# Two buffers for the mixed rows of a chunked scan, an earlier place for the mixing, earlier factor loads, and a reordered second tile in the output phases

**Profiler page.** The page is one execution under the profiler, slowest core; times in us unless marked ns, Lnnn a source line. Parts: engine busy times, 40 slices in busy tenths (PEclk is TensorE's granted clock), DMA queues, the critical chain, the costliest instruction groups (busy, mean ns, idle before and its releaser), DMA issues. The chain is left out here.

```text
span 1707.6 us, 45060 instructions; the slowest of 8 cores (1678.9 to 1707.6 us)
## 1 busy us (share of the span) xinstructions
PE 1428.7 (84%) x19096; PEld 1059.2 (62%) x19096; DVE 1105.5 (65%) x1963; ACT 866.9 (51%) x1710; POOL 414.8 (24%) x312
## 2 busy tenths in 40 slices
PE   4999999999489598888888888977775798688778
PEld 3666666666346477777776767766764455566545
DVE  5888888776685677777777777555646433346543
ACT  5777777665552454545454445433433333546433
POOL 1111111110045433333333434133301233000011
PEclk8999999999789699999999999976987899699789
DMA  7254444365963522232222222335245711822251
GB/s 211 107 199 151 150 151 150 134 235 185 278 207 125 150 77 76 77 91 86 77 77 77 76 77 89 76 100 156 76 137 196 237 62 46 237 83 87 71 171 43
DMA packets 132959, 217.25 MB, mean 127 GB/s; under 512 B 53740, under 2 KB 55564, under 8 KB 132760
## 3 DMA queue, kind: packets, MB, share of 16 engines
q1 hardware_dynamic: 132760, 214.39, 39.9%
HBM read 152.48 MB, written 61.88 MB: 126 GB/s over the span
## 5 line engine op out<-in xcount | busy, mean ns | idle before, releaser
L1711 ACT CAST a_tu<-a_pm 128x512 f16<-128x512 f32 (+1 forms) x198 | 114.9, 580 | 242.7 <-PE a_pu L1496 237.7
L1810 POOL TENSOR_TENSOR a_sc<-a_sc,masks 128x512 f32<-128x512 f32 (+1 forms) x68 | 95.4, 1404 | 331.9 <-DVE a_sc L1869 331.9
L1920 DVE TENSOR_TENSOR a_mp<-a_pm,masks 128x512 f16<-128x512 f32 (+1 forms) x198 | 127.4, 669 | 70.9 <-PE a_pm L1482 70.8
L1869 DVE TENSOR_TENSOR a_sc<-a_psc,masks 128x512 f32<-128x512 f32 (+1 forms) x130 | 80.5, 661 | 128.5 <-PE a_psc L1461 93.8
L666 POOL TENSOR_TENSOR a_rn<-a_clip,a_minus_half 128x8 f32<-128x8 f32 x34 | 55.7, 1637 | 384.0 <-DVE a_clip L730 384.0
L828 PE MATMUL a_pk<-a_wk,a_mix_high 128*128 128x512 f32 x256 | 147.1, 575 | 0.1
L1494 PE MATMUL a_pm<-a_tu,a_mp 128*128 128x64 f16 (+1 forms) x1584 | 123.7, 197 | 23.4 <-DVE a_mp L1920 21.9
L1494 PEld LDWEIGHTS a_pm<-a_tu,a_mp 128*128 128x128 f16 (+1 forms) x1584 | 103.3, 100 | 62.4 <-DVE a_mp L1920 36.5
L1637 PE MATMUL a_pch<-wv,a_mix_high 128*128 128x512 f32 x208 | 122.0, 586 | 0.8 <-issue 0.8
L1496 PE MATMUL a_pu<-a_mp,a_tu 128*128 128x64 f16 (+1 forms) x1584 | 122.2, 196 | 0.0
L1711 ACT CAST a_tu<-a_pu 128x512 f16<-128x512 f32 (+1 forms) x198 | 116.6, 589 | 0.0
(11 more groups left out here) (458 smaller groups left out, 4252.1 us busy)
## 6 DMA issues: line engine op xcount, KB each, us to landing
factors<-a_stage SPq DMA_DIRECT2D x110, 256.0 KB, 2.4
a_wr<-in_a_w_in SPq DMA_DIRECT2D x8, 2048.0 KB, 9.9
a_xs<-in_x_tiles SPq DMA_DIRECT2D x20, 516.0 KB, 4.3
tok_k<-a_kh SPq DMA_DIRECT2D x34, 256.0 KB, 3.4
tok_b<-a_bh SPq DMA_DIRECT2D x34, 256.0 KB, 3.8
early_fac_a<-factors SPq DMA_DIRECT2D x17, 512.0 KB, 4.4
early_fac_sb<-factors SPq DMA_DIRECT2D x17, 512.0 KB, 4.4
early_fac_k<-factors SPq DMA_DIRECT2D x17, 512.0 KB, 5.4
```

Of the source, the lines that this page charges most:

```text
L1711: last = nc.scalar.copy(half_cols(tu[t % 2][0:w, group[g], i, 0:w], b, i), src)
L1810: nc.gpsimd.tensor_tensor(a, a, m["ident"][0:w, 0:w].unsqueeze(1).to_broadcast([w, 4, w]), ALU.subtract).then_inc(nega_ready, 1)
L1869: nc.vector.tensor_tensor(sc[0:w, 0:2 + t % 2:1 + t % 2, 4 * q + e:4 * q + 4:2, 0:w], score_bank(t, q)[e][0:w, :].rearrange("p (i k c) -> ...
L1920: nc.vector.tensor_tensor(half_cols(mp[l][0:w, group[g], 0:w], b, 1), pm[g][0:w, 0:HH * w // 2].rearrange("p (h n c) -> p h n c", h=HH, c= ...
```

**Timings so far.**

| | us |
|---|---|
| median of 3 runs (lowest, highest) | 1706.08 (1705.1, 1711.25) |
| the profiled execution, its own time | 1709.45 |
| its span on the slowest core (core 4) | 1707.6 |
| spans of the 8 cores | 1678.9 to 1707.6 |

**Task.**

```python
xv = x + (xprev - x) * mu[2]                      # mixed rows
v = xv @ w_in[2]                                  # values
def step(S, inp):                                 # the scan, over all rows
    r_t, w_t, k_t, v_t, kk_t, a_t = inp
    sa = einsum('bhvk,bhk->bhv', S, -kk_t)
    S = S * w_t + sa[..., None] * (kk_t * a_t) + v_t[..., None] * k_t
    return S, einsum('bhvk,bhk->bhv', S, r_t)
# both layers, after the mixer's output o (gated):
z = layer_norm(ALPHA * x + o @ w_out, ln_g, ln_b)
x = z + sigmoid(z @ ple_w_gate) * (p @ ple_w_proj)
# between the layers: the shared keys and values
k, v = layer_norm(x, kv_ln_g, kv_ln_b) @ w_kv
```

**Modification.** In the scan the mixed rows and their parts get two buffers, by the parity of the tile. GpSimd forms the difference between the second and third of its four subtractions of the next tile's blocks, VectorE mixes four of eight blocks after level 3 and four after level 4, and ScalarE splits the result ahead of its copies of x at the end of the levels. The queue asks for factors b and k of a used tile once the score products of the tile before are taken, and for r after the output of the tile before, both ahead of the wait for the state product and of the token data; only the first used tile (the sample) keeps the old place, though its three loads have the new waits. The weight pieces that w_out is loaded through now lie in the two mixing buffers and not in three buffers of their own. In the output phases y's parts of the second tile are taken between the residual sum and the norm statistics of the first, the second y is loaded ahead of the gate weights (layer 0), and the gain and bias of the last tile's norms are applied on VectorE and not on GpSimd.

```diff
--- before.py
+++ after.py
@@ -1207,16 +1207,16 @@
         x_rows = early.x_rows
         place = nc.sbuf_base
         fac_kr = sb("fac_kr", [P, NB, P])
-        mix_high = nc.alloc_sbuf_tensor_at("a3_mix_high", [P, NB, P], FP22, offset=place)
-        place = nc.sbuf_base
-        mix = sb("mix", [P, NB, P])
-        mix_low = nc.alloc_sbuf_tensor_at("a3_mix_low", [P, NB, P], FP22, offset=place)
-        mix_rough = sb("mix_rough", [P, NB, P], BF16)
+        mix_high = [nc.alloc_sbuf_tensor_at("a3_mix_high0", [P, NB, P], FP22, offset=place), sb("mix_high1", [P, NB, P], FP22)]
+        mix, mix_low = [], []
+        for i in range(2):
+            place = nc.sbuf_base
+            mix.append(sb(f"mix{i}", [P, NB, P]))
+            mix_low.append(nc.alloc_sbuf_tensor_at(f"a3_mix_low{i}", [P, NB, P], FP22, offset=place))
+        mix_rough = [sb(f"mix_rough{i}", [P, NB, P], BF16) for i in range(2)]
         st_sample = x_rows[:, :, 0:HD]
         f, s1, s2 = sb("f", [P, NB]), sb("s1", [P, NH]), sb("s2", [P, NH])
         st_prompt = sb("st", [P, NB, HD])
-
-        piece = [sb(f"piece{i}", [P, D]) for i in range(3)]
 
         bank = lambda name: ctx.enter_context(nc.psum_tensor("a3_" + name, [P, 512], F32))
         psc, pm, pu, pch = ([bank(f"{n}{i}") for i in range(2)] for n in ("psc", "pm", "pu", "pch"))
@@ -1255,7 +1255,7 @@
         SCORE_SLOTS = (3, 7, 11, 15)
 
 
-        rooms = [a[:, :, :].rearrange("p j t -> p (j t)") for a in (fac_sb, fac_k, fac_a[1 - T % 2], sc[:, 0, 0:HH, :], sc[:, 0, HH:NH, :])] + piece
+        rooms = [a[:, :, :].rearrange("p j t -> p (j t)") for a in (fac_sb, fac_k, fac_a[1 - T % 2], sc[:, 0, 0:HH, :], sc[:, 0, HH:NH, :], mix[0], mix[1])]
         w_src = io["a_w_out"][0].rearrange("(j p) n -> p j n", p=P)
         cuts = WeightCuts(nc, sem, [(w_src, *w_out, slice(h * HALF, (h + 1) * HALF)) for h in range(2)], rooms)
 
@@ -1372,9 +1372,11 @@
 
                     sp.wait_ge(v_filled, 2 * PRE)
 
+                wait(sp, rs_taken, rs_before(t))
+                for dst, g in ((fac_b, B_), (fac_kr, K_)):
+                    sp.dma_start(dst[:, :, :], io["factors"][rows(tile(t)), g, :, :]).then_inc(full_loaded, 16)
                 wait(sp, o_filled, nth(t) - 1)
-                for dst, g in ((fac_b, B_), (fac_kr, K_), (fac_r, R_)):
-                    sp.dma_start(dst[:, :, :], io["factors"][rows(tile(t)), g, :, :]).then_inc(full_loaded, 16)
+                sp.dma_start(fac_r[:, :, :], io["factors"][rows(tile(t)), R_, :, :]).then_inc(full_loaded, 16)
 
             for i in range(2):
                 sp.wait_ge(early.v_stored[i], 16 * ((FULL + 1 - i) // 2))
@@ -1401,12 +1403,14 @@
                     sp.dma_start(st_sample, io["state0"]).then_inc(s0_loaded, 16)
                 if t < TILES:
 
+                    if full(t) and t > SAMPLE:
+                        load_full(t)
                     wait(sp, p_filled, t)
                     load_tok(t)
                     if t + 2 < TILES:
                         sp.wait_ge(sc_filled, (t + 2) * QUADS)
                         load_scored(t + 2)
-                    if full(t):
+                    if t == SAMPLE:
                         load_full(t)
                     if t == TILES - 1:
 
@@ -1633,9 +1637,9 @@
                     else:
                         wait(pe, state_sum, t)
                 out, cols = pch[h][:, :], slice(h * HALF, (h + 1) * HALF)
-                nc.tensor.matmul(out, mix_rough[:, j, :], wv_low[:, j, cols], start=(j == 0), stop=False)
-                nc.tensor.matmul(out, mix_high[:, j, :], wv[:, j, cols], start=False, stop=False)
-                last = nc.tensor.matmul(out, mix_low[:, j, :], wv[:, j, cols], start=False, stop=(j == NB - 1))
+                nc.tensor.matmul(out, mix_rough[t % 2][:, j, :], wv_low[:, j, cols], start=(j == 0), stop=False)
+                nc.tensor.matmul(out, mix_high[t % 2][:, j, :], wv[:, j, cols], start=False, stop=False)
+                last = nc.tensor.matmul(out, mix_low[t % 2][:, j, :], wv[:, j, cols], start=False, stop=(j == NB - 1))
                 if j == NB - 1:
                     last.then_inc(v_filled, 1)
 
@@ -1717,10 +1721,10 @@
             def split_mix(t):
 
                 act.wait_ge(mix_ready, t + 1)
-                wait(act, v_filled, t * 2)
-                nc.scalar.copy(mix_high[:, :, :], mix[:, :, :]).then_inc(high_ready, 1)
+                wait(act, v_filled, (t - 1) * 2)
+                nc.scalar.copy(mix_high[t % 2][:, :, :], mix[t % 2][:, :, :]).then_inc(high_ready, 1)
                 act.wait_ge(high_ready, t + 1)
-                nc.scalar.copy(mix_rough[:, :, :], mix_high[:, :, :].bitcast(F32)).then_inc(rough_ready, 1)
+                nc.scalar.copy(mix_rough[t % 2][:, :, :], mix_high[t % 2][:, :, :].bitcast(F32)).then_inc(rough_ready, 1)
 
             def take(c, dst, ready, scale=1.0):
                 w = width(c)
@@ -1780,11 +1784,11 @@
                 if 0 <= c < PRE:
                     take_sa()
                 stages(t, lambda l: take_tu(t, l), after)
+                if t + 1 < PRE:
+                    split_mix(t + 1)
                 if t < TILES:
                     act.wait_ge(x_filled, t + 1)
                     take(t, xs, x_ready)
-                if t + 1 < PRE:
-                    split_mix(t + 1)
                 if c >= PRE:
 
                     act.wait_ge(d_ready, nth(c))
@@ -1801,8 +1805,8 @@
 
         @block.gpsimd
         def _(pool):
-            def negate(t):
-                for q in range(4):
+            def negate(t, qs=range(4)):
+                for q in qs:
 
                     pool.wait_ge(sc_taken, t * NB + 2 * q + 2)
                     w = width(t)
@@ -1822,18 +1826,20 @@
             def make_dx(t):
                 pool.wait_ge(x_loaded, 16 * (t + 1))
 
-                wait(pool, v_filled, t * 2)
-                nc.gpsimd.tensor_tensor(mix[:, :, :], x_rows[:, :, 0:P], x_rows[:, :, 1:P + 1], ALU.subtract).then_inc(dx_ready, 1)
+                wait(pool, v_filled, (t - 1) * 2)
+                nc.gpsimd.tensor_tensor(mix[t % 2][:, :, :], x_rows[:, :, 0:P], x_rows[:, :, 1:P + 1], ALU.subtract).then_inc(dx_ready, 1)
 
             def step(t):
                 c = t - 1
                 if t < PRE:
                     pool.wait_ge(high_ready, t + 1)
-                    nc.gpsimd.tensor_tensor(mix_low[:, :, :], mix[:, :, :], mix_high[:, :, :].bitcast(F32), ALU.subtract).then_inc(low_part_ready, 1)
+                    nc.gpsimd.tensor_tensor(mix_low[t % 2][:, :, :], mix[t % 2][:, :, :], mix_high[t % 2][:, :, :].bitcast(F32), ALU.subtract).then_inc(low_part_ready, 1)
                 if t < T:
-                    negate(t + 1)
+                    negate(t + 1, range(0, 2))
                 if t + 1 < PRE:
                     make_dx(t + 1)
+                if t < T:
+                    negate(t + 1, range(2, 4))
                 if t == SAMPLE:
 
                     pool.wait_ge(v_filled, 2 * PRE)
@@ -1847,6 +1853,9 @@
 
             negate(0)
             pool.wait_ge(early.gmul_stored, 16 * FULL)
+            pool.wait_ge(early.gadd_stored, 16 * FULL)
+            for i in range(2):
+                pool.wait_ge(early.v_stored[i], 16 * ((FULL + 1 - i) // 2))
             make_dx(0)
             low_part_of_n(0)
             old.clear(pool)
@@ -1885,13 +1894,14 @@
                 w = width(t)
                 nc.vector.transpose(tu[t % 2][0:w, heads, 1, 0:w], tu[t % 2][0:w, heads, 0, 0:w]).then_inc(turn_taken, 1)
 
-            def mix_rows(t):
+            def mix_rows(t, js=range(NB)):
 
                 dve.wait_ge(dx_ready, t + 1)
-                for j in range(NB):
-                    last = nc.vector.scalar_tensor_tensor(out=mix[:, j, :], in0=mix[:, j, :], scalar=mu[:, 3, j:j + 1],
+                for j in js:
+                    last = nc.vector.scalar_tensor_tensor(out=mix[t % 2][:, j, :], in0=mix[t % 2][:, j, :], scalar=mu[:, 3, j:j + 1],
                                                           in1=x_rows[:, j, 1:P + 1], op0=ALU.mult, op1=ALU.add)
-                last.then_inc(mix_ready, 1)
+                if js[-1] == NB - 1:
+                    last.then_inc(mix_ready, 1)
 
             def take_rs(c, q):
 
@@ -1999,6 +2009,8 @@
                         if l >= 4:
                             for q in (2 * l - 8, 2 * l - 7):
                                 first_turned(t + 1, q)
+                    if t + 1 < PRE and l in (3, 4):
+                        mix_rows(t + 1, range((l - 3) * HB, (l - 2) * HB))
                     if t == TILES and l == 3:
                         cuts.take_low(dve, 0)
                     if c >= PRE and l == 4:
@@ -2010,8 +2022,6 @@
                 stages(t, lambda l: take_m(t, l), after)
                 if t < TILES:
                     take_residual(t)
-                    if t + 1 < PRE:
-                        mix_rows(t + 1)
                     take_corrected(t)
                 if c >= PRE:
```

(38 more changed lines are left out.)

**Predicted.** TensorE was taken to set the scan's pace, starving in each step's tail. Gains of 9 + 8 + 6 + 2 + 2 = 27 us, about 24 kept, gave 1682 us, range 1669 to 1697.

**Effect.** The kernel needs nearly the same time, 0.29% more.

The changed kernel took 1712.01 us (median of 20 runs, 1708.11 at the least), the kernel before 1707.01 us (20 runs) beside it. The ratio is 1.0029, with a 95% interval of 1.0015 to 1.0043: 0.3% slower, clear of noise, where 1682 us and 1.4% faster were forecast. Some executions, of either kernel, are disturbed by a lower clock on one die; the ratios and the times of the experiments leave them out.

The account below looks back on a forecast made before the run.

Parts of the forecast that it names:

- The tail wait goes: Scan, end of each step: moving the mixing removes nearly all TensorE waiting for the first corrected inverses, about 2.1 us a step.
- Level 4 pays for four operations at 1.4 us: Scan, level 4: four mixing operations, 0.34 us each, lengthen the mask-product wait almost fully; 0.8 us a step still gained.
- The clock: Whole kernel: a denser TensorE may be granted less clock, one reason to keep about 24 of 27 us.
- Operations behind level 4 hide: Scan, level 5: the mixing operations ahead of it should mostly hide behind its fill; no size of its own given.
- The factor r, 8 us: Used tiles: asking for factors before the token data takes 8 us of TensorE's 13.1 us wait for fac_r.
- The output phases, 8 us for the second y: Output phases: y's parts taken earlier save about 3 us in each, 6 in all; y's earlier load up to 2 more.
- The last normalised c, 2.4 us: First output phase: VectorE in GpSimd's place for the last normalised c saves some 2.4 us of a 4.9 us wait.
- The move in the second phase: Second output phase: the last tile's norm ends long before its turn, so moving it to VectorE is worth nothing.
- The case for slower: Scan: mask products delayed 2.8 us against 2.1 saved, twelve steps lose about 2 us each, lower clock; 1716 us, chance 0.03.

**Why the prediction was wrong.**

**The main cause.** The mixing was put ahead of a product that TensorE already waited for. Four operations behind level 3 lengthened TensorE's wait at level 4 from 0.66 to 2.7 us in every step. The waits for mask products grew by 2.29 us a step, and 0.42 us of waits came up ahead of the score products, against 2.05 us saved in the tail. A step rose from 40.33 to 41.22 us, 9.2 us over twelve steps, and that outweighs what other parts gained. With the mixing behind levels 4 and 5, and nothing else altered, a step took 38.18 us and the kernel 0.981 of before; with it back at the tail, 40.22 us.

**The tail wait goes: right.** The prediction counted 2.1 us a step for the wait on the first corrected inverses, as the mixing ahead of them moved away. It was 2.07 us a step and became 0.02.

**Level 4 pays for four operations at 1.4 us: the step that failed.** The prediction expected the four operations to lengthen the wait for level 4's mask product almost fully, priced them at 0.34 us each, and kept a gain of 0.8 us a step. The mechanism was named, and mis-sized: the wait grew by 2.05 us (0.66 to 2.71), and all waits for mask products by 2.29. With that alone the saving is gone; the waits ahead of the score products (0.42 us) then make a loss of it. What holds the score products wasn't settled. The price could have been read as too low: in the kernel before, eight such operations took 4.01 us, 0.50 each, since two of them took 1.27 and 1.24 us in every step. In the changed kernel the four took 2.14 us, since the first waited for GpSimd: on core 1 it took 1.35 us where the median is 0.34, while GpSimd's subtraction of the next tile ran.

```profile
930.91 1.64 POOL L1814 TENSOR_TENSOR a_sc<-a_sc,masks 128x512 f32<-128x512 f32 x1 [3.62 <-DVE a_sc L1878]
...
931.34 1.35 DVE L1901 SCALAR_TENSOR_TENSOR a_mix<-a_mix,mu,early_x_rows 128x128 f32<-128x128 f32 x1
```

The Trainium skill, in "SBUF — State Buffer", section "SBUF: two separate sides", says that GpSimd and a VectorE operation with two inputs in SBUF take one port pair as an exclusive lock for a whole instruction. The trace agrees: the mixing operation ends 0.14 us after GpSimd's. In the 88 steps 88 mixing operations ran beside such a subtraction and took 1.35 us; the 616 others met no GpSimd operation and took 0.34 (medians).

**The clock: given the wrong sign, and a cost of both kernels.** The prediction held back 3 us because a denser TensorE might be granted less clock. It was the other way round. In the kernel before the clock fell behind a wait of 1.98 us, in the changed one behind 2.7 us; in the two kernels whose longest recurring wait was 0.7 us (the mixing behind levels 4 and 5, and useless products in the wait) it stayed at 1.00 over the scan, with TensorE busy 405 of 440 us in place of 384. What a low stretch costs at level 4 was measured: ten useless products in the wait, VectorE untouched, took the low clock from 30.3 to 1.7 us and the step from 41.22 to 39.96 us. But the kernel before paid nearly as much in the tail. There TensorE was busy for 36.25 us in the 63 steps with a low stretch and for 35.00 in the 25 without; in the changed kernel for 36.44 us in 64 steps and 34.94 in 24 (comparisons of steps, not tests). So the move of the low stretch explains little of the loss: TensorE's busy time rose by 0.13 us a step, out of 0.89. What the clock did decide is how much there was to win. With the mixing behind levels 4 and 5 a step became 2.15 us shorter than before, and 0.89 us of it is busy time that the full clock gave back. The Trainium skill, in "TensorE: Matmul & The Clock Gate", section "HAM oscillation — how this bites in real kernels", describes a wait that recurs in each round of a kernel and sends the clock down each time, so that the way back is paid again and again. The trace agrees, with a wait for VectorE in the place of the page's wait for a load.

**Operations behind level 4 hide: right.** With mixing there and behind level 5, the mask product of level 5 was in time, and the wait for the first corrected inverses was 0.55 us a step, although the second four took 2.94 us.

**The factor r, 8 us: mechanism right, size off.** The factors of the tiles whose output is needed (the used tiles) were asked for earlier, and 8 of the 13.1 us that TensorE waited for r were to go. On the slowest cores that wait fell from 13.1 to 3.3 us, in the median of the eight from 7.7 to 3.3, so the slowest core overstated what there was to win. The four steps of the used tiles became only 2.1 us shorter (169.9 to 167.8), and 3.3 to 5.0 us in the experiments. Behind the factors other links wait; which one, wasn't settled.

**The output phases, 8 us for the second y: nothing.** The prediction counted 6 us for splitting the second tile's y earlier and 2 for loading it earlier. The parts of y do come earlier. TensorE's gap ahead of the second tile's product shrank from 7.8 to 5.8 us in the first phase and from 5.9 to 3.2 in the second (medians). It was given back: from the turn of z to the first gate product 3.1 us became 4.8 and 5.5. From its first product to its first gate product the second phase took 35.4 us before and 35.2 after; the first took 38.2 and 36.5, but at the second tile's gate product it was no longer ahead (65.4 and 65.8). ScalarE takes z's parts only behind its last gate-weight piece, and that piece comes late. In the changed kernel on core 5, where it came latest, second phase:

```profile
1628.00 2.39 POOL L2098 TENSOR_TENSOR out_z<-out_z,out_par 128x1024 f32<-128x1024 f32 x1
1628.07 3.40 DVE L878 TENSOR_TENSOR out_w_gate_low<-out_c,out_w_gate 128x1024 bf16<-128x1024 f32 x1 [2.70 <-ACT out_w_gate L870]
...
1633.92 1.04 PE L2266 MATMUL out_pturn<-masks,out_z 128*128 128x128 f32 x8
1638.66 1.04 ACT L870 CAST out_w_gate<-out_c 128x1024 fp32r<-128x1024 f32 x1 [8.00 <-DMA out_c<-in_ple_w_gate]
1639.61 1.07 ACT L2352 CAST out_zT_high<-out_pturn 128x512 fp32r<-128x512 f32 x2
```

z is turned at 1633.92, but its parts start at 1639.61, behind a piece that ScalarE waited 8.00 us to be loaded and whose room VectorE freed late: its subtraction took 3.40 us, not 1.22, beside GpSimd's norm. Before, it met the norm too, on six cores of eight, and took 1.59 to 2.89 us there. That this piece sets the phase is read from this trace and was not tried. In the first phase the earlier load of y was expected to free 2 us and lengthened the wait ahead of the second tile's product: with the gate weights asked for first, as before, this wait was 1.9 to 2.6 us, not 3.6 to 8.6. But the second tile's gate product came no earlier (65.6 us behind the first product, 65.8 with y first).

**The last normalised c, 2.4 us: right.** Its gain and bias went from GpSimd to VectorE. From it to the first attention exponential 69.5 us became 66.6. The move in the second phase was held to be worth nothing; the stretch stayed at 98.2 us.

**The range.** From 1669 to 1697 us it excluded the 1712 that came. The case for slower was described in the prediction (mask products delayed, scores behind them, lower clock; 1716 us) and given 0.03; it put the loss at 2 us a step, where 0.89 was measured. The kernel with the mixing one level later came to 1674.6 us: the work was worth moving, to another place.

**What to carry to other kernels.**

Before work is put into a slot of an in-order engine, look at what the next instruction there releases: if the rows show that another engine already waits for it, each microsecond is paid in full, while the next slot may be free. A recurring wait can also cost more than its own length: here the clock fell behind it, for about 1 us a step in the kernel before and in the changed one alike, and moving the wait didn't change that. And when a transfer or an operation is moved earlier, follow it to the next thing that waits in order on the same engine, here a weight piece.

**What was not expected of the hardware.**

- Work that is thrown away made the kernel faster: 2.3 us of products in each of 12 steps, and the step fell by 1.26 us, because TensorE kept 2.4 GHz through the wait.
- A recurring wait of 0.7 us left the clock at 1.00; waits of 1.98, 2.2 and 2.7 us were followed by 0.50 in most steps, for 3.4 us as a rule.
- One VectorE operation of 0.34 us took 1.35 us, and one of 1.22 us took 3.40, when they met a GpSimd operation.
